# Value pages of the sampled attention loaded by SyncE in turn with the key pages, where GpSimd loaded them

### Which function is being tuned?

```python
z = jnp.einsum('bqhd,bkhd->bhqk', q, k) * (HEAD_DIM ** -0.5) + bias[None, :, None, None]
mask = k_pos[None, :] < q_pos[:, None]
log_not = jnp.where(mask, jax.nn.log_sigmoid(-z), 0.0)
shifted = jnp.concatenate([log_not[..., 1:], jnp.zeros_like(log_not[..., :1])], axis=-1)
tail = lax.cumsum(shifted, axis=3, reverse=True)
A = jnp.where(mask, jnp.exp(jax.nn.log_sigmoid(z) + tail), 0.0)
y = jnp.einsum('bhqk,bkhd->bqhd', A, v)
```

### Which lines change?

SyncE issues the value pages too, in a fixed order: the three halves that are left of the first two sequences, then keys and values in turn, each behind the wait that it had before. GpSimd keeps three small instructions in this stage. The semaphore of the first value half also counts the later loads of its slot, so that the wait of TensorE has one form.

```diff
@@ -1928,7 +1928,7 @@
         names = ("bias_zeroed bias_loaded ready counted new_scored new_read new_done new_turned new_kept y_new_done y_new_kept "
                  "turned kt_kept scored z_read placed scanned weighed a_turned at_kept values_done rows_kept y_turned y_kept")
         g = {x_: ph.sem(x_) for x_ in names.split()}
-        v_loaded = [ph.sem(f"v_loaded{x_}") for x_ in range(V_SLOTS)]
+        v_loaded = [keep["v_first_loaded"]] + [ph.sem(f"v_loaded{x_}") for x_ in range(1, V_SLOTS)]
         with ph.block() as block:
             @block.sync
             def _(sp):
@@ -1941,28 +1941,35 @@
                     sp.wait_ge(g["turned"], (b - 2) * NPAGE + (half + 1) * HALF)
                     load_half(sp, T["cache_k"], k[b % 2][:, half * HALF:(half + 1) * HALF, :], table, b, half, k_loaded[b % 2][half])
 
-                for b in range(2, SB):
+                def load_values(b, half):
+                    i = 2 * b + half
+                    if i >= V_SLOTS:
+                        sp.wait_ge(g["values_done"], i - V_SLOTS + 1)
+                    load_half(sp, T["cache_v"], v[i % V_SLOTS], table, b, half, v_loaded[i % V_SLOTS])
+
+                load_values(0, 1)
+                for half in range(2):
+                    load_values(1, half)
+                for b in range(2, 4):
                     for half in range(2):
                         load_keys(b, half)
+                    if b == 2:
+                        for half in range(2):
+                            load_values(2, half)
+                for b in range(SB - 3):
+                    for half in range(2):
+                        load_values(b + 3, half)
+                        if b + 4 < SB:
+                            load_keys(b + 4, half)
                 for n in range(2):
                     at = PROJECT_ORDER[n] * P
                     sp.dma_start(keep["rp_w"][:, n, :, :], T["w_in"].rearrange("(k p) n -> p k n", p=P)[:, :, at:at + P]).then_inc(keep["rp_w_loaded"][n], 16)
 
             @block.gpsimd
             def _(pool):
-                def load_values(b, half):
-                    i = 2 * b + half
-                    if i >= V_SLOTS:
-                        pool.wait_ge(g["values_done"], i - V_SLOTS + 1)
-                    load_half(pool, T["cache_v"], v[i % V_SLOTS], table, b, half, v_loaded[i % V_SLOTS])
-
                 nc.gpsimd.memset(bias[:, :], 0.0).then_inc(g["bias_zeroed"], 1)
                 nc.gpsimd.iota(row_i[:, :], pattern=[[0, 1]], base=0, channel_multiplier=1).then_inc(g["counted"], 1)
                 nc.gpsimd.iota(step_i[:, :], pattern=[[1, ST]], base=0, channel_multiplier=0).then_inc(g["counted"], 1)
-                for b in range(SB):
-                    for half in range(2):
-                        if b or half:
-                            load_values(b, half)
 
             @block.tensor
             def _(pe):
@@ -2017,12 +2024,7 @@
 
                 def values(b, half):
                     i = 2 * b + half
-                    if i == 0:
-                        pe.wait_ge(keep["v_first_loaded"], 16 * HALF)
-                    elif i % V_SLOTS == 0:
-                        pe.wait_ge(v_loaded[0], i // V_SLOTS * 16 * HALF)
-                    else:
-                        pe.wait_ge(v_loaded[i % V_SLOTS], (i // V_SLOTS + 1) * 16 * HALF)
+                    pe.wait_ge(v_loaded[i % V_SLOTS], (i // V_SLOTS + 1) * 16 * HALF)
                     pe.wait_ge(g["at_kept"], i + 1)
                     if half == 0 and b:
                         pe.wait_ge(g["rows_kept"], b)
```

### What does the profiler show before the change?

The page is one execution under the profiler, slowest core; times in us unless marked ns, Lnnn a source line. Parts: engine busy times, 40 slices in busy tenths (PEclk is TensorE's granted clock), DMA queues, the critical chain, the costliest instruction groups (busy, mean ns, idle before and its releaser), DMA issues. The chain is left out here.

```text
span 1443.4 us, 29072 instructions
## 1 busy us (share of the span) xinstructions
PE 1245.0 (86%) x10925; PEld 769.6 (53%) x10925; DVE 594.9 (41%) x1007; ACT 412.9 (29%) x850; POOL 174.6 (12%) x380
## 2 busy tenths in 40 slices
PE   5899989999976888999889987799926999999955
PEld 2465466565644565554569887344414555555421
DVE  3300514464555554466235556223371222222227
ACT  3100205565665563431112322012110111111113
POOL 0100101112121442000000000400001110011040
PEclk9899989999998899999989999799957999999978
DMA  9300305101000894247321000710107679856875
GB/s 359 115 0 0 112 15 161 41 5 46 17 1 17 309 404 129 71 138 258 91 104 18 4 4 3 219 70 30 44 8 287 208 251 349 294 164 231 296 264 179
DMA packets 88554, 191.78 MB, mean 133 GB/s; under 512 B 18523, under 2 KB 41570, under 8 KB 83203
## 3 DMA queue, kind: packets, MB, share of 16 engines
q1 hardware_dynamic: 70244, 142.36, 28.7%
q0 software_dynamic: 11056, 36.45, 7.2%
q10 hardware_dynamic: 7152, 11.55, 2.5%
HBM read 163.01 MB, written 27.31 MB: 132 GB/s over the span
## 5 line engine op out<-in xcount | busy, mean ns | idle before, releaser
L2660 PE MATMUL ex_ps_g<-all_mT,ex_xt 128*64 128x256 f32 x1344 | 156.2, 385 | 4.6 <-DMA all_mT<-in_exp_wu 3.2
L2270 PE MATMUL op_ps_o<-all_hT,op_m_t 128*128 128x512 f32 x256 | 115.7, 608 | 7.8 <-POOL op_m_t L2250 7.8
L2660 PEld LDWEIGHTS ex_ps_g<-all_mT,ex_xt 128*64 128x64 f32 x1344 | 93.7, 138 | 53.7 <-DMA all_mT<-in_exp_wu 4.8
L583 PE MATMUL rp_ps<-all_hT,kv_rp_w 128*128 128x384 f32 (+1 forms) x336 | 107.0, 473 | 0.8 <-PEq L1932 0.8
L352 PE MATMUL fr_big<-all_mT,all_hT 128*128 128x256 f32 (+3 forms) x288 | 95.7, 496 | 3.0 <-DVE all_hT L405 3.0
L1707 PE MATMUL at_ps_p<-all_hT,mix_at_w 128*128 128x363 f32 (+1 forms) x288 | 96.0, 476 | 0.0
L1862 DVE TENSOR_TENSOR_SCAN mix_v_g<-mix_v_g 128x1024 f32<-128x1024 f32 (+3 forms) x32 | 46.8, 1485 | 102.1 <-ACT at_A L1814 72.8
L583 PEld LDWEIGHTS rp_ps<-all_hT,kv_rp_w 128*128 128x128 f32 x336 | 62.5, 190 | 46.5 <-issue 10.9
L2679 PE MATMUL ex_ps_y<-all_hT,ex_hid_T 128*64 128x512 f32 x336 | 80.4, 599 | 4.3 <-DMA all_hT<-in_exp_wd 1.9
L2270 PEld LDWEIGHTS op_ps_o<-all_hT,op_m_t 128*128 128x128 f32 x256 | 48.5, 194 | 66.1 <-issue 57.9
L352 PEld LDWEIGHTS fr_big<-all_mT,all_hT 128*128 128x128 f32 (+1 forms) x288 | 54.6, 190 | 43.5 <-issue 38.2
(11 more groups left out here) (470 smaller groups left out, 2066.7 us busy)
## 6 DMA issues: line engine op xcount, KB each, us to landing
all_mT<-in_exp_wg SPq DMA_DIRECT2D x34, 512.0 KB, 5.8
all_mT<-in_exp_wu SPq DMA_DIRECT2D x34, 512.0 KB, 7.6
all_hT<-in_exp_wd SPq DMA_DIRECT2D x17, 1024.0 KB, 8.0
rp_w_mod<-in_w_mod SPq DMA_DIRECT2D x16, 1024.0 KB, 5.1
sa_v<-in_cache_v POOLq DMA_DIRECT2D x52, 256.0 KB, 5.6
slot_rows<-ex_y ACTq DMA_DIRECT2D x84, 128.0 KB, 5.9
rwkv_R<-in_cache_k SPq DMA_DIRECT2D x32, 256.0 KB, 5.7
rwkv_B<-in_cache_k SPq DMA_DIRECT2D x32, 256.0 KB, 6.1
```

The costliest lines, as they stand in the source:

```text
L583: last = nc.tensor.matmul(ps[:, i % SLOTS, 0:hi - lo], w[:, n % 2, k, :], hT[:, k, lo:hi], start=(k == 0), stop=(k == KT - 1))
L2270: last = nc.tensor.matmul(ps_o[0:m, u, lo:lo + 512], m_t[:, u, k, 0:m], w[:, k, lo:lo + 512], start=(k == 0), stop=(k == KT - 1))
L2660: final = nc.tensor.matmul(ps_g[rows, u, 0:DE], xt[:, k, HALVES[u]], w1[:, u, x_, k, :], start=(k == 0), stop=(k == KT - 1))
```

### How long did it take before?

| | |
|---|---|
| time, median of 3 runs | 1443.01 us (1442.52 to 1445.0) |
| time of the profiled execution | 1445.0 us |
| its span | 1443.4 us |
| TensorE matmul busy | 1245.0 us, 86% |
| VectorE busy | 594.9 us, 41% |
| ScalarE busy | 412.9 us, 29% |
| GpSimd busy | 174.6 us, 12% |
| value pages | 52 + 8 loads of 256 KB by GpSimd |
| key pages in the stage | 24 + 24 loads of 256 KB by SyncE |

### What happened to the run time?

The edit cost 3.0% of the run time.

| | before | after |
|---|---|---|
| time, median (lowest to highest) | 1442.76 us (1441.61 to 1445.0) | 1488.65 us (1480.55 to 1492.95) |
| ratio, 95% interval | | 1.030 (1.0267 to 1.0333), slower |
| time of the profiled execution, its span | 1445.0, 1443.4 us | 1483.82, 1482.1 us |

The head of the page of the changed kernel: TensorE is busy 10.3 us longer than before with the same number of instructions, VectorE and ScalarE stay within 1%, GpSimd does less, and the span is 38.7 us longer.

What follows compares the result with a forecast made beforehand. SyncE's issuing was to bound the sampled attention: 100 pages of 1.1 us from 473, landing at 587, plus a 16.6 us tail gives 604 against 568.61, 35 us more; some 2 us for clock makes 1480 us, range 1468 to 1492.

Steps and rivals of the forecast that it cites:

- The bound: Sampled attention's loop: TensorE and ScalarE set 10.22 us before; SyncE's issuing, 17.6 us for 16 pages, sets it after.
- The price of a page: SyncE's issue of one page with its index from the table: about 1.1 us.
- the rival named in the prediction: 1.1 us comes from two issuing engines disturbing each other; at half, 16 pages fit and time stays 1443 us; same 0.04.
- The landing of the last key page: Sampled attention: SyncE's 100th page is issued at about 583 and lands some 4 us later, at 587.
- The tail behind the last keys: From the last transposes of keys to the projection behind the stage: 16.6 us, ending at about 604 against 568.61.
- 2 us for a lower clock: A TensorE that idles more may be granted a lower clock: some 2 us more.
- The sum: Stage end at about 604 against 568.61, 35 us more, plus some 2 us for the clock: 1480 us.
- GpSimd's freed issuing: Value pages taken off GpSimd shorten nothing, as no step of the sampled attention's loop waits for values.

### Why was the prediction right?

The main cause: with all 16 pages of a sequence on SyncE, its issuing, at 1.12 us a page with the read of the page index, takes 17.96 us a sequence where the loop of TensorE and ScalarE took 10.22 us. SyncE works almost without a wait (1.4 us in the stage), and TensorE waits 32.4 us for key pages. The stage became 40.9 us longer and the kernel went from 1442.76 to 1488.65 us (ratio 1.030, 1.0267 to 1.0333). With the number, size, order, waits and queue of the loads kept but addresses known at build time, the pitch of SyncE is 0.47 us and the kernel takes 1444.65 us against 1447.29 us before (0.9983, 0.9954 to 1.0013): nothing of the loss is left. With the same constant pages and only the reads of the index put back, the kernel takes 1470.03 us, so it is not the choice of pages that saves the time.

- **The bound.** The prediction said that TensorE and ScalarE set the loop before and that SyncE's issuing would after. Both hold: before, TensorE's waits ahead of the transposes ended with ScalarE; after, with key pages.
- **The price of a page**, 1.1 us, taken from four key pages of the kernel before, held at 1.12 us. That GpSimd issues nothing now changed nothing in it, which answers the rival named in the prediction, that two issuing engines disturb each other.
- **The landing of the last key page** was put at 587 us. Its half was transposed from 585.34 us in an execution in which the stage began 2.7 us earlier: 588.0 on the scale of the prediction. The landing itself took 3.0 instead of 4 us; SyncE's start half a microsecond later and 0.02 us more a page made up for it, so that the small miss of 1.0 us is partly luck.
- **The tail behind the last keys** was mis-sized. The prediction counted 16.6 us from the second pair of pages of the last half to the projection behind the stage, and 2 us for a lower clock, for which it gave no row. But the first pair waits for the whole half as well, so the tail before is 18.0 us (550.64 to 568.61); the timeline of TensorE before:

```profile
550.64 1.09 PE L1997 MATMUL sa_ps_t<-all_ident,rwkv_B 128*128 128x128 f32 x8
...
553.13 1.04 PE L2015 MATMUL sa_ps_a<-all_ident,rwkv_g 128*128 128x128 f32 x8
```

After, the tail is 21.5 us (585.34 to 606.88). The 3.6 us go with a lower granted clock. Behind 3.84 us of waiting for the last keys it was 0.50, the lower of the two levels (1.2 GHz), from 585.3 to 591.2 us, and eight transposes of the weights took 1.91 us (589.22). Before, from 552 to 556 us, it was 1.00, the upper level (2.4 GHz), and they took 1.04 us. With constant addresses, where the clock was 1.00 up to 550 us, the tail was 19.1 us; a tail with the clock held high throughout was not tried.
- **The sum.** 37 us were forecast, 40.9 us measured in the stage: the last keys 1.0 us later than forecast, and 21.5 us of tail where 16.6 + 2 were counted. Against the stage before, the last half was transposed 37.4 us later and the tail was 3.6 us longer. The interval of the ratio is 38.5 to 48.0 us more than before, so the forecast of 1480 us was low, by 8.7 us against the median, and its range held. Of these 8.7 us the traces account for 3.9; the rest lies in the spread of the executions, and its cause stays open.
- **GpSimd's freed issuing** was worth nothing, as predicted: no step of TensorE's loop had waited for values before, and the kernel with constant addresses, where GpSimd issues none of these pages either, took the time of the kernel before (ratio 0.9983).

In the pitch, the read of the index is 0.45 us beside 0.47 us of a constant issue: with the reads put back ahead of constant addresses the pitch was 0.92 us and the kernel took 1470.03 us (ratio 1.0139). The last 0.18 us go with an address taken from the register just read. Making four reads ahead of four issues saved nothing (1488.75 us): four reads took 2.42 us in a row, and the issues behind them 0.52 us each. With half of the values back on GpSimd, SyncE took 13.2 to 13.6 us for its 12 pages of a sequence and the kernel 1456.05 us (ratio 1.0075), so the loss goes with the count of pages on SyncE and not with the values standing in its queue.

The Trainium skill, "DMA: Bandwidth & Descriptors", section "Issuing engines are not separate DMA queues", says that issuing from several engines at once saves only the sequencer's time to initiate the DMA, "which is usually small relative to the DMA itself". The first half agrees with the run with constant addresses, where one queue moved 404 GB/s; the second does not hold here: at 404 GB/s the transfer of a 256 KB page takes 0.65 us, an estimate from that rate, and its indexed issue took 1.1 us.

### What carries over to other kernels?

Before moving loads to another engine, multiply the loads of one loop round by the pitch at which that engine has been seen to issue the same kind of load back to back, and compare with the round's length; the time that one load takes to land does not show it (3.1 us here, sooner than before). An indexed load is dearer to issue than a constant one (1.1 against 0.47 us here), reading four indices in a batch did not help, and a second issuing engine can be what keeps the transfers at their rate (404 GB/s with SyncE and GpSimd issuing, 236 GB/s with SyncE alone). When the wait for a whole group gates the first step behind it, count the tail from the first step of the group.

### What did the runs show of the hardware?

With constant addresses one hardware queue carried 402 to 404 GB/s, its issues of 256 KB 0.47 us apart within a group of four, and value pages then landed after 6.8 us, where they landed after 3.1 us at the 237 GB/s of indexed issues: the transfers queue in the first case and not in the second. Index reads by SyncE followed one another at 0.6 us each, although none depends on another. TensorE's granted clock was 0.50 right behind waits of 3.84 to 5.59 us for keys, and 1.00 in the loop before, where the waits ahead of the transposes were 0.25 to 0.83 us.
